# A hybrid decoder block: the order of the query, key and routing work between expert gathers, and three weight blocks kept

### Which function is being tuned?

```python
def peer_ffn(h, w_q, sub_keys, u, v):            # T=512, H=8, K=16, nk=128
    q = (h @ w_q).reshape(b, t_len, H, 2, 128)
    s = jnp.einsum('bthcd,hckd->bthck', q, sub_keys)
    s_top, i_top = lax.top_k(s, K)
    cand = (s_top[..., 0, :, None] + s_top[..., 1, None, :]).reshape(b, t_len, H, K * K)
    best, j = lax.top_k(cand, K)
    i1 = jnp.take_along_axis(i_top[..., 0, :], j // K, axis=-1)
    i2 = jnp.take_along_axis(i_top[..., 1, :], j % K, axis=-1)
    experts, gates = i1 * nk + i2, jax.nn.softmax(best, axis=-1)
    # for each token:
    act = jax.nn.gelu(jnp.einsum('cd,ckd->ck', xc, u[ec]))
    return jnp.einsum('ck,ckd->cd', (act * gc), v[ec])
```

### What was edited?

The eight matmuls of each query half are issued as two groups of four, so a step has four quarters at places 6 to 9 (before: two halves at 3 and 4), and the scores follow at 10 (before 5). The turn of the indices moves from place 0 to 5 and is parted from the turn of the weights (place 3, before 2); the additions of `v` rows are one place later. VectorE finds the best keys at places 11 to 15 (before 6 to 10) and routes at places 0 to 4 of the next step (before 11 to 15 of the same one). ScalarE's copies and exponentials follow. The second half of the weights and keys of heads 5, 6 and 7 is loaded into buffers of its own in tile 1 and kept for tiles 2 and 3; these buffers lie over memory that the earlier projection used. The waits are rewritten to match.

```diff
--- before.py
+++ after.py
@@ -144,7 +144,8 @@
     ring2 = mem.take(2, DC, P)
     st2, mx2 = mem.take(HALF + 1), mem.take(HALF)
     edge = mem.take(NRW)
-    g_row = Space(K.sb, S0, mem.at).take(D)
+    over_S = Space(K.sb, S0, mem.at)
+    g_row, wq_kept = over_S.take(D), over_S.take(3, DC + 1, P)
 
     yT = mem.take(8, P)
     m = mem.take(NRW, P)
@@ -242,6 +243,8 @@
     rw_later = {c: n for n, c in enumerate(c for c in LATER if c >= CR)}
     wo_in = [sem("w_out_in0"), sem("w_out_in1")]
     wq_in = [sem("wq_in0"), sem("wq_in1")]
+    KEPT = [(5, 1), (6, 1), (7, 1)]
+    wq_kept_in = [sem(f"wq_kept_in{j}") for j in range(len(KEPT))]
     tables = sem("tables")
 
     far_set, score_out, score_kept, nmax_kept = (sem(n) for n in ("far_set", "score_out", "score_kept", "nmax_kept"))
@@ -288,6 +291,14 @@
     R = Steps(sem("route_step"), ["cand", "best", "pos", "cut", "best2", "pos2", "row", "col", "hit",
                                   "val", "sum", "idx", "by_row"])
     G = Steps(sem("gelu_step"), ["sq", "poly", "arg", "sum_inv", "gate", "half", "wt", "by_row"])
+
+    def kept_at(n, s):
+
+        return KEPT.index((n % NH, s)) if n >= NH and (n % NH, s) in KEPT else None
+
+    def wq_loads(n, s):
+
+        return sum(kept_at(i, s) is None for i in range(n + 1))
 
     def width(t, br):
         return 32 if br == 0 else (t + 1) * P
@@ -408,10 +419,15 @@
             for n in range(N):
                 t, h = n // NH, n % NH
                 for s in range(2):
-                    if n:
-                        sp.wait_ge(s_out, n)
-                    sp.dma_start(wq[:, s, :, :].rearrange("p c n -> p (c n)"),
-                                 K.wq_sk[2 * h + s]).then_inc(wq_in[s], 16)
+                    j = kept_at(n, s)
+                    if j is None:
+                        if n:
+                            sp.wait_ge(s_out, n)
+                        sp.dma_start(wq[:, s, :, :].rearrange("p c n -> p (c n)"),
+                                     K.wq_sk[2 * h + s]).then_inc(wq_in[s], 16)
+                    elif t == 1:
+                        sp.dma_start(wq_kept[:, j, :, :].rearrange("p c n -> p (c n)"),
+                                     K.wq_sk[2 * h + s]).then_inc(wq_kept_in[j], 16)
                 if h == 3 and t:
                     if t == 1:
                         mixed_in(2)
@@ -952,27 +968,33 @@
                 yield from recurrence(t)
                 yield from mixed(t)
 
-            def queries(n, s):
+            def wq_of(n, s):
+                j = kept_at(n, s)
+                return wq[:, s, :, :] if j is None else wq_kept[:, j, :, :]
+
+            def queries(n, s, half):
                 t = n // NH
-                if s == 0:
+                if s == 0 and half == 0:
                     Am.await_(pe, "h2T1", t)
                     if n == 1:
                         pe.wait_ge(s_kept, 1)
                     if n > 1:
                         pe.wait_ge(idxT_kept, n)
-                    if n > 2:
-                        pe.wait_ge(wT_kept, n - 2)
-                pe.wait_ge(wq_in[s], 16 * n + 16)
-                for c in range(DC):
-                    mm = pe.matmul(ps[:, 4, s * P:(s + 1) * P], wq[:, s, c, :], h2T[:, c, :],
+                j = kept_at(n, s)
+                if j is None:
+                    pe.wait_ge(wq_in[s], 16 * wq_loads(n, s))
+                else:
+                    pe.wait_ge(wq_kept_in[j], 16)
+                for c in range(4 * half, 4 * half + 4):
+                    mm = pe.matmul(ps[:, 4, s * P:(s + 1) * P], wq_of(n, s)[:, c, :], h2T[:, c, :],
                                    start=(c == 0), stop=(c == DC - 1))
-                if s == 1:
+                if s == 1 and half == 1:
                     mm.then_inc(q_out, 1)
 
             def scores(n):
                 pe.wait_ge(q_kept, n + 1)
                 for s in range(2):
-                    mm = pe.matmul(ps[:, 4, (2 + s) * P:(3 + s) * P], q_sb[:, s, :], wq[:, s, DC, :],
+                    mm = pe.matmul(ps[:, 4, (2 + s) * P:(3 + s) * P], q_sb[:, s, :], wq_of(n, s)[:, DC, :],
                                    start=True, stop=True)
                 mm.then_inc(s_out, 1)
 
@@ -982,12 +1004,16 @@
                 pe.wait_ge(s_kept, max(n + 1, 2))
                 if n:
                     pe.wait_ge(idxT_kept, n)
+                if n > 1:
+                    pe.wait_ge(wT_kept, n - 1)
                 pe.matmul(ps[:, 4, 0:16], flat(by_row), of_eight, start=True, stop=True).then_inc(idxT_out, 1)
 
             def weight_rows(n):
 
                 G.await_(pe, "by_row", n)
-                pe.wait_ge(idxT_kept, min(n + 3, N))
+                pe.wait_ge(idxT_kept, min(n + 2, N))
+                if n + 2 < N:
+                    pe.wait_ge(s_kept, n + 3)
                 pe.matmul(ps[:, 4, 16:32], flat(by_row_w), of_eight, start=True, stop=True).then_inc(wT_out, 1)
 
             def add_rows(n, q):
@@ -1021,26 +1047,27 @@
             pe.wait_ge(tables, 9)
             for n in range(2):
                 for s in range(2):
-                    queries(n, s)
+                    queries(n, s, 0)
+                    queries(n, s, 1)
                 scores(n)
             index_rows(0)
             ahead = Ahead((stage for t in range(1, NT) for stage in before(t)), due)
             later_half = Ahead(project_later(ahead), due_later)
             for n in range(N + 2):
                 for tick in range(16):
-                    if tick == (0 if n else 2) and n + 1 < N:
-                        index_rows(n + 1)
-                    if tick == 2:
+                    if tick == 3:
                         if 2 <= n:
                             add_rows(n - 2, 3)
                         if 1 <= n <= N:
                             weight_rows(n - 1)
-                    if tick in (3, 4) and n + 2 < N:
-                        queries(n + 2, tick - 3)
-                    if tick == 5 and n + 2 < N:
+                    if tick == 5 and n + 1 < N:
+                        index_rows(n + 1)
+                    if 6 <= tick < 10 and n + 2 < N:
+                        queries(n + 2, (tick - 6) // 2, tick % 2)
+                    if tick == 10 and n + 2 < N:
                         scores(n + 2)
-                    if tick in (6, 10, 14) and 1 <= n <= N:
-                        add_rows(n - 1, (tick - 6) // 4)
+                    if tick in (7, 11, 15) and 1 <= n <= N:
+                        add_rows(n - 1, (tick - 7) // 4)
                     ahead.until(n, tick)
                     later_half.until(n, tick)
 
@@ -1424,24 +1451,20 @@
                     bring_near(n // NH)
                 for tick in range(16):
                     later_half.until(n, tick - 1)
-                    if tick == 2 and n == 0:
-                        exps(1)
                     if tick == 1 and 1 <= n <= N:
                         tanh(n - 1)
-                    if tick == 3 and n > NH and n % NH == 1:
-                        finish(n // NH - 1, 0)
-                    if tick in (3, 4) and 1 <= n <= N:
-                        if tick == 3:
+                    if tick == 3 and n + 1 < N:
+                        exps(n + 1)
+                    if tick in (4, 5) and 1 <= n <= N:
+                        if tick == 4:
                             keep_weights(n - 1)
-                        blocks(n - 1, tick - 3)
-                    if tick == 5 and n + 2 < N:
+                        blocks(n - 1, tick - 4)
+                    if tick in (5, 9) and n > NH and n % NH == 1:
+                        finish(n // NH - 1, (tick - 5) // 4)
+                    if tick == 10 and n + 2 < N:
                         keep_queries(n + 2)
-                    if tick == 6 and n + 2 < N:
+                    if tick == 11 and n + 2 < N:
                         keep_scores(n + 2)
-                    if tick == 7 and n > NH and n % NH == 1:
-                        finish(n // NH - 1, 1)
-                    if tick == 14 and n + 2 < N:
-                        exps(n + 2)
                     ahead.until(n, tick)
 
         @block_.vector
@@ -1908,14 +1931,14 @@
                     if n == 0 and tick < 2:
                         for part in range(5):
                             (best_keys, route)[tick](1, part)
-                    if tick == (1 if n else 2) and n + 1 < N:
+                    if tick < 5 and 1 <= n < N - 1:
+                        route(n + 1, tick)
+                    if tick == 5 and n + 1 < N:
                         keep_rows(n + 1)
-                    if tick in (5, 9) and n > NH and n % NH == 1:
-                        finish(n // NH - 1, (tick - 5) // 4)
-                    if 6 <= tick < 11 and n + 2 < N:
-                        best_keys(n + 2, tick - 6)
+                    if tick in (7, 11) and n > NH and n % NH == 1:
+                        finish(n // NH - 1, (tick - 7) // 4)
                     if tick >= 11 and n + 2 < N:
```

(2 more changed lines are left out.)

### Where does the old version spend its time?

One profiled execution on the slowest core, in us unless ns is written; L12 is line 12 of the kernel. 1 busy time (PEld: TensorE's weight loads), 2 busy tenths in 40 slices (PEclk: granted clock), 3 DMA queues, 4 the chain that ended last, 5 costly groups with the idle time before them and its releaser, 6 DMA issues.

```text
span 1852.2 us, 22134 instructions
## 1 busy us (share of the span) xinstructions
PE 1278.0 (69%) x7318; PEld 794.6 (43%) x7318; DVE 1144.5 (62%) x3184; ACT 486.2 (26%) x1554; POOL 987.6 (53%) x1075
## 2 busy tenths in 40 slices
PE   6999876876898687758866787588754444444333
PEld 5888644554674454436632344266322112212000
DVE  3334327666765668488766775877666666666650
ACT  1134412443112335422122454331121111111001
POOL 3000003564534567567656666666567666666773
PEclk9999876897988888779876797798877776666667
DMA  5430238899989999999999999999999999999996
GB/s 210 137 117 1 101 113 297 314 411 336 351 301 381 391 391 409 392 380 409 380 413 409 409 409 409 368 380 385 413 409 409 409 409 390 409 409 409 405 409 237
DMA packets 176000, 635.33 MB, mean 343 GB/s; under 512 B 20240, under 2 KB 26384, under 8 KB 174480
## 3 DMA queue, kind: packets, MB, share of 16 engines
q0 software_dynamic: 147456, 536.94, 74.1%
q1 hardware_dynamic: 18560, 79.73, 11.4%
q10 hardware_dynamic: 9872, 17.26, 2.6%
HBM read 626.11 MB, written 5.64 MB: 341 GB/s over the span
## 4 chain that ended last, share of the span: by engine, by line
PE 42%; DMA 21%; DVE 17%; POOL 9%; issue 7%; ACT 3%; ACTq 0%; SPq 0%; POOLq 0%; DVEq 0%
DMA sb<-in_peer_v,sb 13%; PE ps L1012 8%; DVE sb L1834 8%; DMA sb<-in_peer_u,sb 7%; PE ps L967 6%; PE ps L717 5%; POOL sb L514 4%; PE ps L556 4%; POOL sb L503 4%; PE ps L599 4%; PE ps L625 2%; PE ps L930 2%; PE ps L654 1%; PE ps L709 1%; PE ps L975 1%
## 5 line engine op out<-in xcount | busy, mean ns | idle before, releaser
L503 POOL DMA_INDIRECT sb<-in_peer_u,sb x512 | 486.3, 950 | 459.2 <-DVE sb L1819 252.8
L1834 DVE CUSTOM_DVE_ANT_0 sb<-sb,ps 128x1024 f32<-128x1024 f32 x512 | 619.8, 1214 | 165.6 <-DMA sb<-in_peer_u,sb 164.4
L514 POOL DMA_INDIRECT sb<-in_peer_v,sb x512 | 485.7, 949 | 385.9 <-PE ps L1012 238.4
L1012 PE MATMUL ps<-sb 128*32 128x512 f32 x2048 | 355.8, 827 | 353.7 <-DMA sb<-in_peer_v,sb 353.7
L1012 PEld LDWEIGHTS ps<-sb 128*32 128x32 f32 x2048 | 72.6, 135 | 539.8 <-issue 536.4
L967 PE MATMUL ps<-sb 128*128 128x128 f32 x1024 | 158.4, 323 | 26.4 <-ACT sb L1370 20.4
L967 PEld LDWEIGHTS ps<-sb 128*128 128x128 f32 x1024 | 151.2, 236 | 36.5 <-issue 36.0
L717 PE MATMUL ps<-sb 128*128 128x128 f32 (+1 forms) x960 | 126.1, 288 | 1.7 <-DVE sb L1593 1.2
L717 PEld LDWEIGHTS ps<-sb 128*128 128x128 f32 x960 | 118.6, 202 | 15.4 <-issue 11.6
L1378 ACT ACTIVATE sb<-sb 128x32 f32<-128x32 f32 x512 | 112.8, 307 | 1.6 <-issue 0.6
L1563 DVE CUSTOM_DVE_ANT_0 sb<-ps,sb 128x32 f32<-128x32 f32 (+4 forms) x96 | 37.0, 385 | 101.1 <-PE ps L625 61.2
(11 more groups left out here) (254 smaller groups left out, 1632.1 us busy)
## 6 DMA issues: line engine op xcount, KB each, us to landing
sb<-in_wq_sk SPq DMA_DIRECT2D x64, 576.0 KB, 7.8
sb<-in_w_out SPq DMA_DIRECT2D x8, 2048.0 KB, 11.3
sb<-in_w_ch SPq DMA_DIRECT2D x22, 512.0 KB, 4.3
sb<-in_w_ch ACTq DMA_DIRECT2D x20, 512.0 KB
sb<-in_peer_u,sb POOLq DMA_INDIRECT x512, 8.9
sb<-in_peer_v,sb POOLq DMA_INDIRECT x512, 8.8
sb<-in_x SPq DMA_DIRECT2D x8, 512.0 KB, 8.1
sb<-mixed_rows SPq DMA_DIRECT2D x3, 896.0 KB, 9.3
```

Source lines behind the costliest of these rows:

```text
L503: pool.indirect_dma_start(u_ring[:, s, :], None, K.peer_u, bass.IndirectOffsetOnAxis(ap=idx[:, n % 4, j:j + 1], axis=0)).then_inc(u_in[s], 16)
L514: pool.indirect_dma_start(v_ring[:, s, :], None, K.peer_v, bass.IndirectOffsetOnAxis(ap=idxT[:, n % 4, g:g + 1], axis=0)).then_inc(v_in[s] ...
L1012: mm = pe.matmul(ps[32 * j:32 * j + 32, half, :], block[:, n % 2, 4 * j + q, :], v_ring[:, p % RING, half * 512:(half + 1) * 512], start=F ...
L1834: ttr(out=u_ring[:, s, :], in0=u_ring[:, s, :], in1=flat(ps[:, 2:4, :]), scale=1.0, scalar=0.0, op0=mul, op1=add, accum_out=z[:, n % 2, j: ...
```

### How fast was the old version?

| | |
|---|---|
| Median of 3 runs | 1855.12 us (1848.63 to 1857.94) |
| Profiled execution | 1853.95 us, its span 1852.2 us |
| TensorE busy | 1278.0 us, 69% |
| VectorE busy | 1144.5 us, 62% |
| GpSimd busy | 987.6 us, 53% |
| ScalarE busy | 486.2 us, 26% |
| Moved by DMA | 635.33 MB, mean 343 GB/s |
| Granted TensorE clock, mean | 0.801 |

### What was predicted before the run?

Expert-row gathers through nearly full DMA queues (409 GB/s) were taken to set the pace. 1855 less 8.7 us for loads not made and 5 us for gaps filled gave 1842 us, 8 in 10 within 1826 to 1857.

### Faster or slower?

Slower: a run takes 1.6% more time than it did.

The changed kernel takes 1885.26 us (1882.52 to 1889.45, 4 runs) against 1856.07 us for the kernel before: ratio 1.0161, 95% interval 1.0136 to 1.0186, some 29 us slower. The profiled execution took 1889.45 us, span 1887.6 us.

What follows compares the result with a forecast made beforehand.

Steps and rivals of the forecast that it cites:

- Expert rows set the pace: Whole kernel where the change acts: the two gathers move 537 of 635 MB, DMA engines full or nearly so from 360 us.
- moved work pays only by filling gaps: From 360 us: work moved between engines gains only from gaps to 409 GB/s, worth 35, 18 and 2 us by stretch.
- Six loads not made give 8.7 us: Second-half weight blocks of heads 5, 6, 7, last three tiles: 3.54 MB less after 1340 us, queues full, nearly all regained.
- VectorE asks for scores later and waits less for them: Before the first key maximum: VectorE sat idle 72 us for want of scores and would now ask for them later.
- a tenth of the gaps, 5 us, closes: Query and score work ahead of each head's first addition: quarters block TensorE less, winning about 5 of 55 us of gaps.
- The strongest way to the other side: Index turn at place 5 delays first additions 1 us or so in some 20 heads: about 1868 us; slower overall 0.13.

### Why was the prediction wrong?

I forecast 1842 us, 13 less; the kernel takes 1885 us, 29 more.

**The main cause.** TensorE adds `v` rows and so frees the ring that GpSimd gathers into. Three of the four additions of each step went from places 6, 10, 14 to 7, 11, 15. (The fourth went from 2 to 3 and stays there in all that follows.) Putting the three back and nothing else took the changed kernel from 1885.26 us to 1850.87 us, ratio to the kernel before 0.9984 (0.9967 to 1.0000). All of the loss hangs on that one place, but not by itself: the same shift made alone in the kernel before costs 8 us (1864.63 against 1856.58 us).

| | additions at 6, 10, 14 | at 7, 11, 15 |
|---|---|---|
| queries, scores, turns and routing at the old places | the kernel before: 1.0000 | 1.0039 |
| at the new places, three blocks kept | 0.9984 | 1.0161 |

With the three kept blocks alone the kernel before took 1852.05 us (0.9991), so they are not what parts the two rows.

**How it costs 34 us.** Each place can hold a stage of attention or recurrence, and since the move of the queries places 6 to 9 hold a query quarter too, so one place later means behind those. In steps 12 and 20 the stage at place 6 is the recurrence's longest: it took 13.4 us, GpSimd waited 16.0 and 16.1 us to reuse the ring, and each step took 16 us longer than before. With the additions back in steps 4, 12 and 20 alone the kernel took 1868.41 us, so half of the loss is there. Nearly all of the other half is in steps 9 and 17, where a small stage at place 6 has itself to wait 3.0 us for VectorE: with the additions behind it GpSimd waited 10.5 and 10.9 us for the ring and the steps took 55.4 and 55.8 us; with the additions ahead of it, at most 1.0 us at that point, and 47.9 and 46.4 us. From 720 to 1380 us the DMA engines moved 366 GB/s in place of 398.

**Step by step.**

- Expert rows set the pace, and moved work pays only by filling gaps: right as a reading of the kernel. After 1380 us the DMA engines stayed at 407 GB/s, and all the loss is gaps before that.
- Six loads not made give 8.7 us, since all six lie after 1340 us: mis-sized and partly misplaced. With the kept blocks alone the kernel took 1852.05 us, ratio 0.9991 (0.9977 to 1.0005), so 0 to 4 us. Three of the six were issued at 1210, 1250 and 1299 us, where the queues have gaps anyhow (386 and 395 GB/s in the 60 us windows there, before the change). The three of tile 3 do show about their 4.3 us in each trace with kept blocks. Why the medians give even less, and what tile 2's three give, is not settled.
- VectorE asks for scores later and waits less for them: the mechanism is right (72.3 us fell to 27.4) and bought nothing in the changed kernel, where the wait for `u` rows rose from 164.4 to 235.6 us. With the additions back the first wait is as short (29.3 us) and the second is 196.4 us.
- "The long waits belong to the attention and recurrence stages, which stay in place", so a tenth of the gaps, 5 us, closes: this is the step that failed. The stages did stay, but the additions moved across them, and the sum has no term for that; it counts only what was taken from in front of the additions. In its place came a loss: one place put a 13.4 us stage, and one that has itself to wait for VectorE, ahead of them, and it cost 34 us (1885.26 against 1850.87 us). A gain is there too: the changed kernel is 19 us ahead at step 6. With the additions back the kernel ends some 3 us ahead of the kernel before (1850.87 against 1854.30), as much as with the kept blocks alone (1852.05), so the moved work as a whole gave nothing measurable in place of 5 us.
- The strongest way to the other side is an addition held back behind the index turn, for 1868 us: the ring is the right one and the lever is wrong. (Its own terms, 1 us in each of 20 heads on top of 1842 us, give 1862 and not 1868.) TensorE does wait 3.4 us ahead of that turn in step 10, but it waits as long (3.65 us) with the additions back, where the kernel is not slower than before. That step takes 46.6 us in both.

**What was a partner at most.** The output weights of tiles 2 and 3 are issued 11 us after the end of the long stage, where before the change they went out as it ended, since SyncE's list has them behind a wait for the key scores; TensorE then waits 13.3 and 10.9 us. The Trainium skill, page "DMA: Bandwidth & Descriptors", section "Anatomy of one DMA — SWDGE (gpsimd) path", says that DMA engines do not wait on semaphores and that any wait is the issuing sequencer's. The trace agrees: the load goes out at 943.69 us, right behind the weight block it stood behind. Loading these weights first gave 8 to 12 us (1873.03 us), but with the additions back it gave nothing measurable (1849.40 against 1850.87 us).

**Left open.** How the 16 us in each of steps 12 and 20 part between the order and TensorE's clock. In the profiled run of the changed kernel the long stage ran at the 1.2 GHz level in both steps, 13.4 us against 7.6 us at 2.4 GHz, some 12 us more in the two steps together. Where the addition stood behind the stage at or near full clock, GpSimd waited only 7 to 9 us: in the old order with later additions (clock 1.00) the two steps were as long as before, and in the changed kernel with the output weights first (0.90 and 0.93) they took 54 and 51 us, 5 and 4 more than before. The other 11 or 12 us of each jump hang on the clock and the late weights together, and no run with the additions late parts these two. That the place of the additions decides over the whole is shown by the put-back; whether it acts in these two steps by way of the clock is not.

### What carries over to other kernels?

When gathers run in a ring, the operation that frees the ring is the one whose place counts. Before moving it by one place, list what stands at the place it crosses, since places have no equal length: one of them held 13.4 us here, another a wait for a third engine. Compare step by step with the put-back too, and not with the old kernel alone: steps 9 and 17 looked 1 or 2 us better than before and were 8 and 9 us worse than they could be. And to find which part of a wide reorder hurts, put back one part in the new kernel and make that part alone in the old one; the two answers (34 and 8 us) together show an interaction that either alone would hide.

### What did the runs show of the hardware that was not expected?

TensorE stayed at the 1.2 GHz level through 14 us in which the profile has it busy all the time (919 to 933 us, clock 0.50, and again at 1321 to 1335), while the same stage had a clock of 1.00 in the kernel before, where key scores and an addition ran right ahead of it. In the changed kernel it had idle gaps of 0.85 and 1.67 us and a query quarter of 2.05 us just before. With the additions put back there is such a gap too (1.71 us) and such a quarter (2.04 us), but an addition of 2.58 us stands between them and the stage, and the clock was 1.00. An addition right ahead is not needed, though: with the output weights first and the additions late the same things stand ahead of the stage as in the changed kernel (gaps of 0.65 and 1.67 us, a quarter of 2.05 us), and the clock rose 1.5 us into the stage. That kernel:

```profile
926.00:928.00 2.00, 2.00 (x10) 1.27 (x10) 0.53 (x2) 0.00 (x0) 1.44 (x2) 0.62 1.02 408
928.00:934.00 6.00, 6.00 (x40) 3.78 (x38) 0.00 (x0) 0.00 (x0) 0.94 (x1) 1.00 0.98 392
```

What kept it down in the other is open. The Trainium skill, page "TensorE: Matmul & The Clock Gate", Part 1, says that the throttled state is the default and that activity releases it. The last kernel's trace agrees (0.62, then 1.00 in a stage without a gap); but 14 us of busy rows did not release it in the changed kernel, and there the measurement decides.
